# A hybrid decoder layer: the ten main input tiles transposed by transfers from ScalarE's queue instead of by TensorE

### What does this kernel compute?

```python
def layer(x, ...):
    h = rmsnorm(x, g_pre_mix)                    # x * rsqrt(mean(x^2) + EPS) * g
    proj = jnp.einsum('bld,dn->bln', h, w_in)    # D_MODEL = 2048
    u_pool, q, k, v, g_ret, g_a, g_r = jnp.split(proj, _split_points(IN_SPLITS), axis=-1)
    ...
    q = rotary(q.reshape(B, L, N_HEADS, DK), pos)
    k = rotary(k.reshape(B, L, N_HEADS, DK), pos) * (DK ** -0.5)
    v = v.reshape(B, L, N_HEADS, DV).astype(jnp.float32)
    o, R = retention(q, k, v, ret_state)
    ...
```

### What does the change do?

ScalarE issues a transposing transfer of each of the ten tiles, from the bf16 buffer to `hT`, right after it has scaled the tile; TensorE's transposes of these tiles are gone. VectorE waits for the transfer and multiplies `hT` by the norm vector in place. The buffers are free again when the transfer has landed, and SyncE's and VectorE's waits for TensorE's last transpose are now waits for the transfers. The store of `np_h` counts on another semaphore.

```diff
...
@@ -347,6 +347,7 @@
         d_v = [S("d_v%d" % i) for i in range(2)]
         d_g = [S("d_g%d" % i) for i in range(6)]
         d_mask = S("d_mask")
+        d_xt = [S("d_xt%d" % i) for i in range(2)]
         d_st = [S("d_st%d" % i) for i in range(5)]
         d_sto = [S("d_sto%d" % i) for i in range(5)]
         d_wo = [S("d_wo%d" % i) for i in range(16)]
@@ -528,8 +529,6 @@
                                        rhs=kp[t][:, blk * 512:(blk + 1) * 512], start=(t == 0), stop=(t == 6))
                     ins.then_inc(p_M.h, p_M.up((fc, blk)))
                     release((2 * bank, 2 * bank + 1), (a_M, fc) if blk == 0 else (v_M, fc))
-                if fc in TA_AFTER_M:
-                    transpose_x(7 + TA_AFTER_M[fc])
 
             rbf_key = None
             gate = 0
@@ -785,7 +784,7 @@
                 dst = xa[idx % 2]
                 w.wait_ge(d_x[idx % 3], idx)
                 if idx >= 9:
-                    w.wait_ge(p_tr, idx - 2)
+                    w.wait_ge(d_xt[idx % 2], idx - 2)
                 w.wait_own(a_nrm)
                 e.activation(out=dst, in_=xf[idx % 3], func=AF.Square, scale=RD,
                              accum_out=stat[:, 2 * idx:2 * idx + 1]).then_inc(a_nrm.h, a_nrm.up())
@@ -799,6 +798,10 @@
                 w.wait_own(a_nrm)
                 e.activation(out=dst, in_=xf[idx % 3], func=AF.Copy, scale=stat[:, 2 * idx + 1:2 * idx + 2]).then_inc(
                     a_nrm.h, a_nrm.up(("h", idx)))
+                w.wait_own(a_nrm)
+                c0 = XORD[idx - 7] * 128
+                e.dma_start_transpose(out=hT[:, :, c0:c0 + 128], in_=dst).then_inc(
+                    d_xt[idx % 2].h, d_xt[idx % 2].up(idx, 16))
 
             def square(t):
                 w.wait_ge(d_ht[t], "all")
@@ -1042,8 +1045,13 @@
             def evict_x(idx):
                 pb = 4 + 2 * (idx % 2)
                 c0 = (idx if idx < 7 else XORD[idx - 7]) * 128
+                if idx >= 7:
+                    w.wait_ge(d_xt[idx % 2], idx)
+                    e.tensor_tensor(out=hT[:, :, c0:c0 + 128], in0=hT[:, :, c0:c0 + 128], in1=bc(gT[:, 0, :], 1, 128),
+                                    op=ALU.mult).then_inc(v_hT.h, v_hT.up(idx))
+                    return
                 w.wait_ge(p_tr, idx)
-                e.tensor_tensor(out=(hT0 if idx < 7 else hT)[:, :, c0:c0 + 128],
+                e.tensor_tensor(out=hT0[:, :, c0:c0 + 128],
                                 in0=PSb(pb, 2).rearrange("p (k n) -> p k n", k=16), in1=bc(gT[:, 0, :], 1, 128),
                                 op=ALU.mult).then_inc(v_hT.h, v_hT.up(idx))
 
@@ -1174,7 +1182,8 @@
             w.wait_ge(p_M, (15, 1))
             w.wait_own(v_M)
             w.wait_own(v_hT)
-            w.wait_ge(p_tr, 16)
+            w.wait_ge(d_xt[0], 16)
+            w.wait_ge(d_xt[1], 15)
             e.memset(qTm, 0.0).then_inc(v_st.h, v_st.up("zero"))
             w.wait_ge(d_cs, "all")
             for hp in range(4):
@@ -1549,7 +1558,7 @@
                 d_cs.h, d_cs.up("all", 16))
             for idx in range(10, 17):
                 load_x(idx)
-            e.dma_start(out=np_h, in_=spraw[:, 8:15, :]).then_inc(d_misc.h, d_misc.up("all", 16))
+            e.dma_start(out=np_h, in_=spraw[:, 8:15, :]).then_inc(d_nc.h, d_nc.up("old", 16))
             w.wait_ge(p_M, (15, 1))
             e.dma_start(out=mask, in_=mask_in[0].rearrange("p (a h n) -> p a h n", a=2, h=2)).then_inc(
                 d_mask.h, d_mask.up(0, 16))
@@ -1655,7 +1665,7 @@
                     load_dx(t + 2)
                 if t + 3 < 9:
                     load_fx(t + 3)
-            for sem in [d_misc, d_np, d_nr, d_nc] + d_sto + d_y:
+            for sem in [d_np, d_nr, d_nc] + d_sto + d_y:
                 w.wait_own(sem)
 
         programs = (tensor_program, scalar_program, vector_program, gpsimd_program, sync_program)
```

More of the change, by code:

```diff
@@ L338, in build_program @@
             "a_gl", "a_dn"))
-        d_gt, d_tab, d_ident, d_cs0, d_cs, d_hist, d_wpool, d_nr, d_np, d_sc0, d_sc, d_nc, d_misc, d_gb, d_yc = map(S, (
-            "d_gt", "d_tab", "d_ident", "d_cs0", "d_cs", "d_hist", "d_wpool", "d_nr", "d_np", "d_sc0", "d_sc", "d_nc", "d_misc",
+        d_gt, d_tab, d_ident, d_cs0, d_cs, d_hist, d_wpool, d_nr, d_np, d_sc0, d_sc, d_nc, d_gb, d_yc = map(S, (
+            "d_gt", "d_tab", "d_ident", "d_cs0", "d_cs", "d_hist", "d_wpool", "d_nr", "d_np", "d_sc0", "d_sc", "d_nc",
             "d_gb", "d_yc"))
@@ L366, in build_program @@
                   a_cast, a_sg, a_b, a_cv, a_gl, a_dn, d_gt, d_tab, d_ident, d_cs0, d_cs, d_hist, d_wpool, d_nr,
-                  d_np, d_sc0, d_sc, d_nc, d_misc, d_gb, d_yc] + d_x + d_ht + d_wk[0] + d_wk[1] + d_qk + d_u + d_v + d_g + [d_mask] + d_st + d_sto
+                  d_np, d_sc0, d_sc, d_nc, d_gb, d_yc] + d_x + d_ht + d_wk[0] + d_wk[1] + d_qk + d_u + d_v + d_g + [d_mask] + d_xt + d_st + d_sto
                  + d_wo + d_h2 + [d_gf] + d_bx + d_x1 + d_ut + d_up + d_dn + d_fg + d_fx + d_dx + d_y)
```

### What does the profiler show before the change?

The page is one execution under the profiler, slowest core; times in us unless marked ns, Lnnn a source line. Parts: engine busy times, 40 slices in busy tenths (PEclk is TensorE's granted clock), DMA queues, the critical chain, the costliest instruction groups (busy, mean ns, idle before and its releaser), DMA issues.

```text
span 2131.5 us, 32860 instructions; the slowest of 8 cores (2124.2 to 2131.5 us)
## 1 busy us (share of the span) xinstructions
PE 2084.3 (98%) x12304; PEld 1160.6 (54%) x12304; DVE 988.8 (46%) x1777; ACT 784.4 (37%) x1603; POOL 104.6 (5%) x200
## 2 busy tenths in 40 slices
PE   5999999999999999999999999999999999999998
PEld 3455565556555655654456666666666665444443
DVE  3666634663566356634546555545555452000023
ACT  2753611451154125313345555555555552000010
POOL 1000000000000000100000000000000001001000
PEclk9999999999999999999999999999999999999999
DMA  9962673276338433947764433334343346927288
GB/s 158 220 166 81 146 128 70 85 151 103 65 115 150 79 75 110 167 79 185 208 173 86 79 60 69 70 62 78 60 71 69 62 77 132 166 58 138 62 257 274
DMA packets 99552, 247.42 MB, mean 116 GB/s; under 512 B 27306, under 2 KB 61610, under 8 KB 85810
## 3 DMA queue, kind: packets, MB, share of 16 engines
q0 software_dynamic: 28736, 133.18, 37.1%
q1 hardware_dynamic: 68068, 102.70, 15.5%
q10 hardware_dynamic: 2592, 9.44, 1.1%
HBM read 327.83 MB, written 46.35 MB: 176 GB/s over the span
## 4 chain that ended last, share of the span: by engine, by line
PE 94%; DMA 2%; DVE 2%; issue 1%; ACT 1%; DVEq 0%; POOL 0%; SPq 0%; ACTq 0%; POOLq 0%
PE ps L754 32%; PE ps L680 18%; PE ps L770 16%; PE ps L548 6%; PE ps L560 6%; PE ps L733 5%; PE ps L574 2%; PE ps L527 2%; PE ps L502 2%; DMA arena<-wk 1%; DMA arena<-arena 1%; PE ps L694 1%; PE ps L585 1%; PE ps L665 1%; PE ps L490 1%
## 5 line engine op out<-in xcount | busy, mean ns | idle before, releaser
L754 PE MATMUL ps<-arena 128*128 128x384 bf16 (+1 forms) x4224 | 687.9, 326 | 1.3 <-DMA arena<-arena 1.3
L754 PEld LDWEIGHTS ps<-arena 128*128 128x128 bf16 x4224 | 413.2, 98 | 275.9 <-issue 1.7
L680 PE MATMUL ps<-arena 128*128 128x384 bf16 (+1 forms) x2304 | 379.6, 326 | 0.0
L770 PE MATMUL ps<-arena 128*128 128x512 bf16 x1584 | 342.2, 379 | 0.4 <-DVE arena L1382 0.4
L680 PEld LDWEIGHTS ps<-arena 128*128 128x128 bf16 x2304 | 224.8, 98 | 147.7
L770 PEld LDWEIGHTS ps<-arena 128*128 128x128 bf16 x1584 | 154.9, 98 | 187.4 <-issue 0.8
L1337 DVE SCALAR_TENSOR_TENSOR arena<-arena 128x1184 f32<-128x1184 f32 x88 | 127.7, 1451 | 267.1 <-ACT arena L1005 257.8
L932 ACT ACTIVATE arena<-ps 128x386 f32<-128x386 f32 x144 | 70.5, 492 | 281.6 <-PE ps L680 243.1
L560 PE MATMUL ps<-arena 128*128 128x512 bf16 x640 | 150.4, 379 | 0.0
L548 PE MATMUL ps<-arena 128*128 128x384 bf16 (+2 forms) x768 | 140.8, 335 | 1.2 <-DVE arena L1200 0.9
L1340 DVE SCALAR_TENSOR_TENSOR arena<-arena 128x1184 f32<-128x1184 f32 x88 | 127.7, 1451 | 9.5 <-DVE arena L1337 0.5
(11 more groups left out here) (147 smaller groups left out, 1915.7 us busy)
## 6 DMA issues: line engine op xcount, KB each, us to landing
arena<-wup POOLq DMA_DIRECT2D x44, 1024.0 KB, 7.8
arena<-wg POOLq DMA_DIRECT2D x48, 512.0 KB, 10.5
arena<-wdn POOLq DMA_DIRECT2D x44, 512.0 KB, 8.5
arena<-xall SPq DMA_DIRECT2D x17, 1024.0 KB, 6.9
arena<-sr SPq DMA_DIRECT2D x64, 256.0 KB, 3.8
nr_s<-arena SPq DMA_DIRECT2D x64, 256.0 KB, 2.3
x1d<-arena SPq DMA_DIRECT2D x9, 1024.0 KB, 4.4
arena<-x1d SPq DMA_DIRECT2D x9, 1024.0 KB, 10.8
```

What stands on the lines that cost most here:

```text
L680: ins = e.matmul(ps[:, bank * 512:bank * 512 + c1 - c0], lhsT=gate_slot(hp, i)[:, kc, :], rhs=hT[:, kc, 126 + c0:126 + c1], start=(kc == 0 ...
L754: ins = e.matmul(ps[:, bank * 512:bank * 512 + c1 - c0], lhsT=wb[:, kc, hf * 128:(hf + 1) * 128], rhs=h2T[:, kc, c0:c1], start=(kc == 0), ...
L770: ins = e.matmul(PSf(bank), lhsT=actT[:, kc, 128 * t:128 * t + 128], rhs=DS[down_slot(pc)][:, kc % 4, :], start=(kc == 0), stop=(kc == NJ ...
```

### How fast was the old version?

| | us |
|---|---|
| median time | 2134.68 |
| profiled execution, its time | 2133.4 |
| profiled execution, span of its slowest core (core 3) | 2131.5 |
| TensorE busy | 2084.3 (98%) |
| VectorE busy | 988.8 (46%) |
| ScalarE busy | 784.4 (37%) |
| granted TensorE clock, mean | 0.995 |
| busy share of the DMA engines, 84 to 100 us / 100 to 110 us / 110 to 120 us | 0.95 / 0.99 / 0.52 |
| the same, 999 to 1005 us / 1021 to 1026 us (transposes of line 1613) | 1.14 / 0.87 |

### Faster or slower?

Run time went up by 2.8%.

The kernel got slower: 2198.68 us median against 2134.43 us, a ratio of 1.0279 (95% interval 1.0252 to 1.0306), so about 60 us. In some executions of either kernel one die runs at a lower granted clock and takes longer; the medians hold these executions too, the ratio leaves them out. The profiled execution's slowest core is core 1, with a span of 2195.3 us; core 1 of the kernel before had 2125.7 us.

What follows compares the result with a forecast made beforehand. ScalarE was taken to pace the stage of M: 26 us of issues, less 3.7 us of waits, plus about 1 us of norm waiting, made 2134.7 + 23.5, about 2158 us, range 2139 to 2182.

Steps and rivals of the forecast that it cites:

- What bounds the stage: Stage building M: ScalarE sets the pace though TensorE looks full; two input tiles and three evictions take it 10.93 us.
- That an issue occupies ScalarE: Stage of M: ten transposing transfers issued by ScalarE between its norms, nine on the path, adding 26 us.
- The mean issue time: ScalarE's transfer issues in the stage of M: 2.9 us each, from nine older issues of 1.7 to 5.4 us.
- the whole term: Stage of M: nine issues on ScalarE's path at 2.9 us each, 26 us.
- every issue at 5 us: Slow case for ScalarE's issues in the stage of M: each takes 5 us, giving about 2178 us.
- That a transfer lands in 4.3 to 7.7 us: Stage of M: a transfer's landing in 4.3 to 7.7 us fits the new period of about 8.5 us per tile.
- that the two buffers would rarely bind: Stage of M: with landing inside the period of about 8.5 us per tile, the two buffers should rarely bind.
- The prediction's sum: Whole kernel: 2134.7 us plus 23.5 us for the later end of the stage of M, about 2158 us.
- the case that it priced: Stage of M: nine issues at 2.9 us on ScalarE's path, the stage ending some 23 to 24 us later.
- the exact price of TensorE's transposes in this stage: Stage of M: ten removed transposes of about 1.06 us, at most 10.6 us, of which about 3.7 us come back.

### Why was the prediction wrong?

**What bounds the stage: right.** The prediction said that ScalarE, not TensorE, paces the stage of M, so that removing ten transposes of 1.06 us gives little and every microsecond added to ScalarE's program is lost. In the profile after, TensorE waits 59.6 us for ScalarE's evictions of M, for which it did not wait before, and 64.7 us of ScalarE's time go to the nine issues on the path.

**That an issue occupies ScalarE: right, and nothing is given back.** An issue of a transposing transfer stands in ScalarE's instruction stream for 1.4 to 30.8 us. On core 1, the slowest, the stage of M ended 69.5 us later and the span was 69.6 us longer; on the others the two differ by up to 5 us.

**The mean issue time: the step that failed.** The prediction took 2.9 us for an issue, as a mean between the 2.14 us median and the 5.4 us maximum of nine older transfers on SyncE's queue, and so 26 us for nine. It did raise the mean for the busy DMA engines, but not nearly enough. Measured: 64.7 us for nine on core 1, 7.2 us each, and 47.4 to 61.3 us on the others. One of them alone took 30.8 us (18.0 to 30.8 us over the cores), longer than the whole term on core 1, and five of the others took 5.3 to 6.1 us. The maximum of nine older issues was taken for a bound on the worst case (every issue at 5 us gave 2178 us); those nine had never met a bulk load of weights: on core 3, where they were read, GpSimd's queue moved nothing from 990 to 1110 us.

**That a transfer lands in 4.3 to 7.7 us: wrong; that the two buffers would rarely bind: right, but of no help.** The first transfer took 39.2 us to land, the median was 9.6 us, more than the 8.5 us that the prediction gave a tile. ScalarE still waited for a buffer only once, for 1.8 us. The wait came elsewhere: the issue behind the first transfer stood until that had landed, and VectorE, which runs in order, stood 28.7 us for it ahead of its half of the evictions of M.

**The main cause of the 60 us.** The transposing transfers met bulk loads on the DMA engines and landed late, and ScalarE, which paces the stage, stood in its own issues for 64.7 us where the prediction had 26. The loss has two parts, told apart by holding the bulk loads back:

- The hold of ScalarE by issues, with little of the collision left. With the weights held back until the last transposing transfer had landed, and each tile's load until the transfer of the tile three before it had landed, all ten transfers landed in at most 5.6 us on core 1, the nine issues on the path took 22.7 us, and the kernel took 2157.2 us: 24.2 us above the kernel before. Some of these loads still ran into the next issue (one issue of 2.8 us met 2.1 us of a load; the three that met none took 1.4 to 2.1 us), so that the hold alone is worth less than 24.2 us. The prediction's sum was 2158 us, and this run is near the case that it priced; that they agree to 1 us, with 26 us put for the 22.7, is in part luck.
- The collision of these transfers with bulk loads, the other 36 us or so, up to the 2194 us that the ratio of 1.0279 stands for. The first transfer was issued at 83.12 us; ScalarE's end of a tile's norm releases the load of the tile three behind it at the same moment, and at 84.83 us GpSimd starts 2 MB of V weights. With the weights alone held back until the last issue, the longest issue of core 1 fell from 30.8 to 6.8 us and the stage ended 29.6 us earlier; with each tile's load held back too, 16.5 us earlier again, with issues of 2.07 us in the median. In the run with both held back in this way nine transfers landed in 4.3 to 5.4 us, and the tenth, beside the weights, in 28.9 us.

The rival, that transposing by DMA is as slow by itself, is out by those 4.3 to 5.4 and 28.9 us. The total times of the two runs that held loads back only until the last issue, 2188.4 and 2174.6 us, show less than this, because the loads then met the tenth transfer and TensorE stood 20 us behind VectorE on core 1 (8 to 22 us over the cores); with the loads released only after its landing, that wait is gone.

What in the transfer crawls: 512 KB go in 2080 packets of about 250 bytes. Plain transfers of the same 512 KB in pieces of 256 bytes, which leave the tiles untransposed, also took up to 24.6 us on core 1 beside the same weights (the kernel took 2162.9 us), but let these land in 17.4 us, near the 16.2 us of the kernel before; beside the transposes they took 33.2 us, and from 114 to 118 us all queues together moved 34 GB/s with every engine counted as busy. The plain pieces agree with that, 24.6 us beside the weights against a minimum of 4.1 us; whether the pieces of 250 bytes that the profile counts are what the engines take turns by, no run shows. That both sides slow down when one of them transposes was measured here; what inside the engines does it, the runs do not settle. Nor do they settle what sets the length of a single issue: with a load of 1 MB starting beside them, two took 1.4 and 1.5 us and four 5.3 to 6.1 us.

Also open is the exact price of TensorE's transposes in this stage, which the prediction put at up to 3.7 us of waits. Leaving them out in the way tried here moved the release of the buffers to VectorE, made ScalarE wait 13.2 us and cost some 9 us. And with the transfers issued by SyncE, and the loads held back, the kernel took 2149.6 us: ScalarE was free of the issues, but on core 3 seven of the ten transfers started 0.4 to 2.4 us after a tile's load and took up to 8.1 us to land. What that would give without the collisions was not measured.

### What carries over to other kernels?

Before an engine's program is given a DMA issue, price the issue as work of that engine, and look up what else is on the DMA engines in the very stretch: here a transposing transfer of 512 KB cost 1.4 to 2.1 us of issue and 4.3 to 4.4 us to land with no load beside it, and up to 31 and 39 us beside bulk loads. If the engine that issues it paces the stage, the move can lose even when the busy engine on the page, here TensorE at 98%, is relieved. When a term of a sum rests on a spread of 1.7 to 5.4 us, ask which traffic the long ones met, and whether the new place has more of it.

### What did the runs show that was not expected?

- Two transposes and bulk loads in flight together brought the DMA engines down to 34 GB/s, with the busy share at its full height; the share alone says nothing of what is moved.
- An issue can stand until the transfer ahead of it in its queue has landed: 30.8 us, ending within 0.3 us of that landing on every core. Issued when the earlier ones had landed, it took from 1.4 us up to 6.1 us on core 1.
- TensorE's granted clock, core 1, from 80 to 150 us (the fields are busy time and count of each engine, then the clock, DMA share and GB/s), before and after:

```profile
80.00:150.00 70.00, 67.92 (x446) 36.62 (x444) 44.27 (x51) 49.67 (x61) 5.46 (x10) 1.00 0.74 181
```

```profile
80.00:150.00 70.00, 31.61 (x115) 12.31 (x114) 15.94 (x21) 24.03 (x35) 1.05 (x2) 0.71 0.87 123
```

In the kernel after, TensorE stood for most of 91 to 122 us, and the clock was at its lower level, 1.2 GHz, for part of this stretch and of the one behind it: a mean of 0.71, stands included, where the kernel before had 1.00, which is 2.4 GHz. A matmul of M took 455 ns in the mean instead of 379 ns. It cost little of the 60 us, as ScalarE waited for TensorE only 4.3 us from 80 to 210 us, against 5.1 us in this stage before.
